# Eight small weight products turned round: weights as the stationary side

## What was changed

All eight units go to TensorE, and their sides are exchanged: 128 x 128 blocks of the weights are the stationary side and the two columns of `CS` move. Eight matmuls in a row add up 128 features, two such groups make a unit, and the result lies in columns at once. The copies to `ROWS`, the turning matmuls and VectorE's 16 sums for unit 3 are gone. TensorE's order is now: units 0 to 3, the norm of the context tokens, units 4 to 7. The first unit of swiglu weights is loaded ahead of units 4 to 7 instead of behind unit 7.

```diff
--- before.py
+++ after.py
@@ -51,8 +51,6 @@
 DVE_UNIT = 23
 FIRST_UNITS = NF + 1
 ADA_ORDER = (0, 4, 1, 5, 2, 6, 3, 7)
-ADA_DVE = (3,)
-ADA_PE = tuple(n for n in range(8) if n not in ADA_DVE)
 ADA_CTX = 20
 ADA_SUMS = (18, 14, 14, 14) + (11,) * 7 + (8, 12, 12, 12, 11)
 NRING = 6
...
+        def ada_bank(n):
+            return PS[n if n < NRING else n - 4]
...
-                    n = a - 8
-                    if n in ADA_DVE:
-                        sp.wait_ge(s_adv, ADA_DVE.index(n) + 1)
-                    else:
-                        sp.wait_ge(s_ada, ADA_PE.index(n) + 1)
+                    sp.wait_ge(s_col, a - 8 + 1)
...
                 sp.dma_start(dst, src).then_inc(s_const, 16)
             ada(1)
             tokens_in(0)
-            for n in range(2, 8):
+            ada(2)
+            ada(3)
+            unit(first_source(0), 1)
+            for n in range(4, 8):
                 ada(n)
-            unit(first_source(0), 1)
             unit(first_source(1), 0)
             ada(8)
...
-            def ada_rows(n):
-
-                r = ADA_PE.index(n)
-                dve.wait_ge(s_ada, r + 1)
-                dve.tensor_copy(ROWS[:, r % 2, :], PS[r % 4][0:2, 0:UC]).then_inc(s_rows, 1)
-
-            def ada_mods(n):
-                a, ps = ADA_ORDER[n], PS[ADA_PE.index(n) % 4] if n in ADA_PE else None
-                src = PS[6][:, 16 + 4 * (n % 4):20 + 4 * (n % 4)] if ps is None else ps[:, UC:UC + 4]
+            def first_mods(n):
+
+                a = ADA_ORDER[n]
                 dve.wait_ge(s_col, n + 1)
-                dve.tensor_tensor(MODS[:, bass.ts(a, 2), :], src.rearrange("p (t s) -> p t s", t=2), BA[:, bass.ts(a, 2), :],
-                                  ALU.add).then_inc(s_mods, 1)
+                dve.tensor_tensor(MODS[:, bass.ts(a, 2), :], ada_bank(n)[:, 0:4].rearrange("p (t s) -> p t s", t=2),
+                                  BA[:, bass.ts(a, 2), :], ALU.add).then_inc(s_mods, 1)
...
-            ada_rows(0)
+            first_mods(0)
+            first_mods(1)
+            first_gain(0)
             add_squares(0, 0)
-            ada_rows(1)
-            ada_mods(0)
+            first_mods(2)
+            first_mods(3)
+            first_gain(1)
             norm_mean(0, 0)
-            for n in range(16):
-                ada_sum(n)
-            ada_rows(2)
-            ada_mods(1)
-            first_gain(0)
             norm_diagonal(0, 0)
             dve.wait_ge(s_exp, 1)
             dve.tensor_scalar(LG[:, :], LG[:, :], -1.0, None, ALU.mult).then_inc(s_lg, 1)
-            ada_rows(4)
-            ada_mods(2)
             dve.wait_ge(s_rb, J[0, 0] + 1)
             for k in range(KT):
                 scaled(0, 0, k)
-            ada_mods(3)
-            first_gain(1)
-            ada_rows(5)
-            ada_mods(4)
-            ada_rows(6)
-            ada_mods(5)
+            first_mods(4)
+            first_mods(5)
             first_gain(2)
             block_low(0)
-            ada_rows(7)
-            ada_mods(6)
-            ada_mods(7)
+            first_mods(6)
+            first_mods(7)
             first_gain(3)
...
             def first_columns(n):
 
-                r = ADA_PE.index(n)
-                pe.wait_ge(s_rows, r + 1)
+                pe.wait_ge(s_first[n], 16)
+                if n >= NRING:
+                    pe.wait_ge(s_mods, n - 4 + 1)
                 for t in range(2):
-                    ins = pe.matmul(PS[r % 4][:, UC + 2 * t:UC + 2 * t + 2], ROWS[:, r % 2, t * P:(t + 1) * P],
-                                    ID[0:2, 0:2], start=True, stop=True)
+                    for k in range(KT):
+                        ins = pe.matmul(ada_bank(n)[:, 2 * t:2 * t + 2], AW[n][:, k, t * P:(t + 1) * P], CS[:, k, :],
+                                        start=(k == 0), stop=(k == KT - 1))
                 ins.then_inc(s_col, 1)
...
-            def first_product(n):
-
-                r = ADA_PE.index(n)
-                pe.wait_ge(s_first[n], 16)
-                if r >= 4:
-                    pe.wait_ge(s_mods, ADA_PE[r - 4] + 1)
-                for k in range(KT):
-                    ins = pe.matmul(PS[r % 4][0:2, 0:UC], CS[:, k, :], AW[n][:, k, :], start=(k == 0), stop=(k == KT - 1))
-                ins.then_inc(s_ada, 1)
-
             pe.wait_ge(s_cs, 1)
-            first_product(0)
-            pe.wait_ge(s_const, 16 * 6)
-            first_product(1)
-            first_columns(0)
-            first_product(2)
+            for n in range(4):
+                first_columns(n)
             norm_sum(0, 0)
-            first_columns(1)
-            first_product(4)
-            first_columns(2)
             norm_scale(0, 0)
-            pe.wait_ge(s_ms, J[0, 0] + 1)
-            ctx_columns(3, 0)
-            first_product(5)
-            first_columns(4)
-            first_product(6)
-            first_columns(5)
-            first_product(7)
-            first_columns(6)
-            first_columns(7)
-            pe.wait_ge(s_mods, 6)
```

More of the change, by code:

```diff
@@ L121, in ada_sums_done @@
 def ada_sums_done(p):
-    return 16 * len(ADA_DVE) + sum(ADA_SUMS[:max(0, p + 1)])
+    return sum(ADA_SUMS[:max(0, p + 1)])
 def ada_units_done(p):
-    return 8 - len(ADA_DVE) + ada_sums_done(p) // 16
+    return 8 + ada_sums_done(p) // 16
 def sums_count(a):
-    return min(a, ADA_CTX - 1) - 8 + len(ADA_DVE) + 1 + 2 * max(0, a - ADA_CTX + 1)
+    return min(a, ADA_CTX - 1) - 8 + 1 + 2 * max(0, a - ADA_CTX + 1)
 def layer(nc, x, ctx, c2, ada_units, w_units, w2_units, b_ada, norm_g, final_g, decay, ws, bs, cosine, sine, consts, powers, ident, out):
@@ L182, in layer @@
         AS = at("AS", [P, 3, 2, UC], F32, R + 24576)
-        ROWS = at("ROWS", [2, 2, UC], F32, R + 30720)
         XCB = at("XCB", [P, KT, CTX], F32, R + 32768)
@@ L281, in layer @@
         s_cs = sem("silu_c_ready")
-        s_ada = sem("ada_product_ready")
-        s_rows = sem("ada_rows_copied")
         s_asum = sem("ada_sum_chain")
@@ L1277, in ada_sum @@
                 j, k, v = n // 16, n % 16 // 2, n % 2
-                a = ADA_DVE[j] if j < len(ADA_DVE) else 8 + j - len(ADA_DVE)
+                a = 8 + j
                 if n % 16 == 0:
@@ L1281, in ada_sum @@
                     if j >= 3:
-                        e = j - 3
-                        dve.wait_ge(s_col, 1 + (ADA_DVE[e] if e < len(ADA_DVE) else 8 + e - len(ADA_DVE)))
+                        dve.wait_ge(s_col, a - 3 + 1)
                 dst, w, c = AS[:, j % 3, v, :], AW[a % 8][:, k, :], CS[:, k, v:v + 1]
@@ L1886, in latent_columns @@
                 ins.then_inc(s_col, 1)
-            def first_product(n):
-                r = ADA_PE.index(n)
-                pe.wait_ge(s_first[n], 16)
-                if r >= 4:
-                    pe.wait_ge(s_mods, ADA_PE[r - 4] + 1)
-                for k in range(KT):
-                    ins = pe.matmul(PS[r % 4][0:2, 0:UC], CS[:, k, :], AW[n][:, k, :], start=(k == 0), stop=(k == KT - 1))
-                ins.then_inc(s_ada, 1)
-            pe.wait_ge(s_cs, 1)
-            first_product(0)
-            pe.wait_ge(s_const, 16 * 6)
-            first_product(1)
-            first_columns(0)
-            first_product(2)
+            pe.wait_ge(s_cs, 1)
+            for n in range(4):
+                first_columns(n)
             norm_sum(0, 0)
-            first_columns(1)
-            first_product(4)
-            first_columns(2)
             norm_scale(0, 0)
-            pe.wait_ge(s_ms, J[0, 0] + 1)
-            ctx_columns(3, 0)
-            first_product(5)
-            first_columns(4)
-            first_product(6)
-            first_columns(5)
-            first_product(7)
-            first_columns(6)
-            first_columns(7)
-            pe.wait_ge(s_mods, 6)
+            for n in range(4, 8):
+                first_columns(n)
             def ctx_gate_up(p):
```

## The program it belongs to

```python
m_x = split(silu(c) @ w_ada + b_ada, 9)        # w_ada: 1024 x 9216
m_c = split(silu(c_ctx) @ w_ada + b_ada, 9)
x   = x   + 0.5 * m_x[2] * swiglu(modulate(rmsnorm(x,   g0), m_x[0], m_x[1]), w1, w2)
ctx = ctx + 0.5 * m_c[2] * swiglu(modulate(rmsnorm(ctx, g0), m_c[0], m_c[1]), w1, w2)
...                                            # mixer, second swiglu, final rmsnorm
```

## Where the time went without the edit

| | before |
|---|---|
| time, median of 3 runs | 2191.95 us (2185.79 to 2193.21) |
| the profiled execution: time, span | 2189.39 us, 2187.6 us |
| mean granted TensorE clock | 0.981 |
| TensorE (PE) busy | 2098.4 us, 96% |
| VectorE (DVE) busy | 1542.5 us, 71% |
| chain that ended last, share of PE | 83% |
| first `ctx_gate_up` matmul starts at | 44.68 us |

### One profiled run, no edit

One profiled execution on the slowest core, in us unless ns is written; L12 is line 12 of the kernel. 1 busy time (PEld: TensorE's weight loads), 2 busy tenths in 40 slices (PEclk: granted clock), 3 DMA queues, 4 the chain that ended last, 5 costly groups with the idle time before them and its releaser, 6 DMA issues.

```text
span 2187.6 us, 28755 instructions
## 1 busy us (share of the span) xinstructions
PE 2098.4 (96%) x10408; PEld 1753.2 (80%) x10408; DVE 1542.5 (71%) x2198; ACT 680.3 (31%) x1063; POOL 742.8 (34%) x452
## 2 busy tenths in 40 slices
PE   8999999999999999989999967898999999999997
PEld 4999978888888888778888866676888888888886
DVE  4987687777777777676353465579777777777767
ACT  4234433223232232273212111235323223232322
POOL 1000054444343443253322121365434444343431
PEclk9999999999999999989999989899999999999998
DMA  7964320111101111131010423320110111101112
GB/s 304 351 242 145 126 74 33 58 58 58 58 29 58 58 58 58 68 120 60 12 47 18 147 96 113 111 97 28 58 58 29 58 58 58 58 29 58 58 39 77
DMA packets 37321, 181.35 MB, mean 83 GB/s; under 512 B 4352, under 2 KB 5632, under 8 KB 22912
## 3 DMA queue, kind: packets, MB, share of 16 engines
q1 hardware_dynamic: 37248, 180.35, 22.9%
HBM read 175.09 MB, written 5.24 MB: 82 GB/s over the span
## 4 chain that ended last, share of the span: by engine, by line
PE 83%; DVE 11%; ACT 3%; issue 2%; DMA 1%; POOL 1%; DVEq 0%; SPq 0%; ACTq 0%
PE PS L1837 13%; PE PS L1839 12%; PE PS L1838 12%; PE PS L1997 12%; PE PS L1998 12%; PE PS L1999 12%; PE PS L1940 3%; DVE AS L1309 2%; DVE X L1465 1%; PE PS L1895 1%; DVE ACC L1172 1%; DVE V L1773 1%; PE PS L2192 1%; ACT HH L797 1%; DMA AW<-w_units 1%
## 5 line engine op out<-in xcount | busy, mean ns | idle before, releaser
L1465 DVE SCALAR_TENSOR_TENSOR X<-PS,GATE,X 128x512 f32<-128x512 f32 x704 | 484.3, 745 | 182.9 <-PE PS L1839 182.9
L642 POOL TENSOR_TENSOR WVL<-WR,WVH 128x512 fp32r<-128x512 f32 x168 | 238.4, 1430 | 561.7 <-ACT WVH L853 560.9
L1837 PE MATMUL PS<-PXH,W2H 128*128 128x512 f32 x672 | 264.9, 394 | 5.3 <-DVE X L1465 5.3
L1997 PE MATMUL PS<-HH,WVH 128*128 128x512 f32 x672 | 264.4, 393 | 0.0
L1998 PE MATMUL PS<-HL,WVH 128*128 128x512 f32 x672 | 263.9, 393 | 0.0
L1839 PE MATMUL PS<-PXH,W2L 128*128 128x512 f32 x672 | 263.8, 393 | 0.0
L1838 PE MATMUL PS<-PXL,W2H 128*128 128x512 f32 x672 | 262.5, 391 | 0.0
L1999 PE MATMUL PS<-HH,WVL 128*128 128x512 f32 x672 | 262.3, 390 | 0.0
L642 POOL TENSOR_TENSOR WVL<-ST,WVH 128x512 fp32r<-128x512 f32 x125 | 185.7, 1486 | 80.2 <-ACT WVH L853 79.9
L1837 PE MATMUL PS<-HH,WH 128*128 128x512 f32 x416 | 168.7, 406 | 0.9 <-POOL HL L633 0.7
L616 POOL TENSOR_TENSOR WL<-WR,WH 128x2048 fp32r<-128x2048 f32 x20 | 91.9, 4596 | 216.4 <-ACT WH L776 216.4
(11 more groups left out here) (258 smaller groups left out, 4418.7 us busy)
## 6 DMA issues: line engine op xcount, KB each, us to landing
WR<-w_units SPq DMA_DIRECT2D x89, 1024.0 KB, 5.4
W2R<-w_units SPq DMA_DIRECT2D x44, 512.0 KB, 3.5
AW<-w_units SPq DMA_DIRECT2D x32, 512.0 KB, 4.3
AW<-ada_units SPq DMA_DIRECT2D x12, 1024.0 KB, 13.2
W2RB<-w_units SPq DMA_DIRECT2D x22, 512.0 KB, 3.6
AW<-w_units SPq DMA_DIRECT2D x8, 1024.0 KB, 6.7
X<-x SPq DMA_DIRECT2D x2, 2048.0 KB, 9.9
out<-OUT SPq DMA_DIRECT2D x2, 1024.0 KB, 4.2
```

The lines of the kernel that those rows point to most:

```text
L642: pool.tensor_tensor(WVL[:, slot], src, WVH[:, slot].bitcast(F32), ALU.subtract).then_inc(s_wl, 1)
L1465: dve.scalar_tensor_tensor(xv, y_bank(n)[:, :], GATE[:, 2 * f, d, 0:1], xv, ALU.mult, ALU.add).then_inc(s_fyd, 1)
L1837: pe.matmul(dst, wh, xh, start=first, stop=False)
L1997: pe.matmul(bank[:, :], wh, xh, start=first, stop=False, skip_group_check=True)
```

## Forecast, written ahead of the run

TensorE was taken to bound the kernel; 6.4 us, eight units at 54.5 us and some 3.5 us of norm start the gate-and-up product at 64.5 us, 20 us later, passed on nearly whole: 2211 us, range 2203 to 2218 us.

## Timing with the edit

New time over old: 1.0087, so slower.

The kernel became slower: 2208.94 us (median of 4 runs, 2207.92 to 2212.29) against 2189.39 us (median of 4 runs, the three of the table before and one more, 2185.79 to 2193.21), a ratio of 1.0087 with a 95% interval of 1.0074 to 1.0100.

What follows compares the result with a forecast made beforehand.

Steps and rivals of the forecast that it cites:

- TensorE bounds the stage, and a shift of the first swiglu reaches the end nearly whole: From the first gate-and-up product on: TensorE full, 50.00 of 50.00 us in a stretch, no slack to absorb a later start.
- Almost without a pause: Old kernel's eight modulation units: TensorE was said to work through them nearly without idling, from 6.4 us to 44.7 us.
- the sum of the new stage: Start of the gate-and-up product: 6.4 us before the units, 54.5 us for eight, some 3.5 us between, giving 64.5 us.
- Two columns behave like one, and the clock is never raised: Eight units: two-column matmuls expected to act like the 128x1 stream at the kernel's end, clock staying low, 0.213 us a record.
- the 24 records that the prediction put ahead of it: One-column matmuls at the old kernel's end, said to take 3.11 us before the granted clock fell.
- the half that it gave to the stream: Last half of 2160 to 2170 us in the old kernel, said to be spent on 128x1 matmuls with TensorE busy throughout.
- A unit takes 32 records of 0.213 us, 54.5 us for eight: Modulation units after the change: 32 records each instead of 16, at the low-clock pace, 6.8 us a unit.
- The norm between them takes some 3.5 us, the first swiglu starts at 64.5 us: Between units four and five: norm sum, mean, power, diagonal and scale, some 3.5 us; gate-and-up product then starts 20 us later.
- The first swiglu product starts at the low clock, 1 to 2 us lost, and about 1 us of waits goes away: First gate-and-up product: 1 to 2 us lost to the low clock, about 1 us of its waits for the tokens removed.
- Earlier loads are worth nothing while TensorE is late: Weight loads moved forward in the change: claimed to bring no gain because TensorE reaches their use late.
- The way to no slowdown: Units: two-column matmuls raise the clock, about 3.6 us a unit, start near 41 us, 2188 us; within 0.3% given 0.10.
- the forecast's alternative: Same case of two-column matmuls raising the clock in the units: 2188 us, within 0.3% of before; that outcome given 0.10.

## Afterwards

### Why the prediction was right

The main cause: the eight units' matmuls, with the weights stationary and only two columns moving, run at TensorE's low clock throughout (0.213 us for a record, where one with two columns took 0.104 us while the clock was up), so that a unit takes 6.8 us where a product with 256 moving columns took 3.62 us and its turning 0.60 us. The first swiglu starts at 64.21 us instead of 44.68 us, and TensorE, busy for all of 50.00 us in a stretch of that stage (150 to 200 us), has nothing to take up the 19.5 us. When the same weight blocks moved 128 columns, the clock rose and the kernel took 2188.26 us, against 2192.37 us for the kernel before beside it.

Point by point:

- *TensorE bounds the stage, and a shift of the first swiglu reaches the end nearly whole.* Right for a shift of this size. It was 19.5 us at its start, 19.7 us at the last `ctx_down`, the second product of the first swiglu on the context tokens (283.22 against 263.51 us), and the medians differ by 19.6 us. Small shifts were not passed on so exactly: with twelve dense matmuls placed ahead of the units the start was 1.8 us earlier, and that lead was gone at 961 us. "Almost without a pause" left out a wait of 2.56 us of the old stage and the slow product behind it (5.73 us); the sum of the new stage doesn't use them.
- *Two columns behave like one, and the clock is never raised.* Right, and then shown. The evidence ahead of the change was the end of the old kernel, where the granted clock fell to 0.50 while TensorE, busy for all of 10.00 us, spent about half of them on one-column matmuls. That evidence was read loosely. A mean of 0.87 over 10 us at the levels 1.00 and 0.50 leaves 2.6 us at the low one, so the fall lies near 2167.4 us, inside the 24 records that the prediction put ahead of it; and two records with 512 columns (2.05 us from 2168.13 us on) stand in the half that it gave to the stream. The 0.213 us that the sum uses come from the 16 records behind the fall. With dense matmuls placed ahead of the units, the clock was up when they began (15 records in 1.56 us), then fell, and stood at 0.50 while TensorE was busy for 4.00 of 4.00 us with two-column matmuls.
- *A unit takes 32 records of 0.213 us, 54.5 us for eight.* The two groups of four took 27.3 and 27.2 us, 54.5 together.
- *The norm between them takes some 3.5 us, the first swiglu starts at 64.5 us.* It took 3.57 us (33.47 to 37.04), and the start was at 64.21 us.
- *The first swiglu product starts at the low clock, 1 to 2 us lost, and about 1 us of waits goes away.* Both were put too small. 28 records lie 0.21 us apart instead of 0.11, which is 2.8 us lost. The waits for the tokens, the 0.94 us wait ahead of the first `ctx_down` and the restarts behind them are gone, about 2.5 us together. That the two nearly cancel was luck: from the first gate-and-up matmul to the first `ctx_down` it was 13.61 us before (44.68 to 58.29) and 13.89 us after (64.21 to 78.10).
- *Earlier loads are worth nothing while TensorE is late.* The runs agree, but don't test it alone. With the sides put back and all else as changed, the early load among it, the kernel took 2196.20 us, a ratio to before of 1.0018 (1.0009 to 1.0028): the rest of the change is no gain by itself. Nor does the time show that VectorE was busy 8.2 us less after the change (1534.3 against 1542.5 us).
- *The way to no slowdown: the clock is raised, start near 41 us, 2188 us.* It didn't happen with two columns. With 128 columns it did: a start at 40.04 us and 2188.26 us, a ratio of 0.9976 (0.9962 to 0.9989). So the forecast's alternative was rightly priced, and it was the low clock that held back the arrangement without row copies: with it up, the kernel is 4.1 us faster than before.

The Trainium skill, in the page "TensorE: Matmul & The Clock Gate", section "Part 1: The HAM clock gate (the "warmup" mystery)", says that "the default state is throttled, and activity releases the throttle". The runs here agree: with 128 columns the first records came 0.21 us apart and the later ones 0.105. They add that a TensorE that the profile shows as busy was not enough: with dense matmuls placed ahead of the units it was busy for 6.00 of 6.00 us on two-column matmuls (14 to 20 us), and the granted clock stood at 0.50.

### What to carry to other kernels

Before turning a small product round so that the weights are stationary, ask what the moving side will be: a long stream of weight loads with one or two columns behind each ran at half the clock here, and left the next stage to start at it too. Such a stream that stays can be given repeated columns; here 128 columns in place of two did not lengthen the records and gave 24 us of start back. No width between 2 and 128 was run, so how few columns would do is open. Look for a stretch of the same shape elsewhere in the old trace, as at the end of this kernel, before trusting a count of matmuls.

### What the runs showed of the hardware

A granted clock that falls under a fully busy TensorE was seen when twelve dense matmuls ran ahead of the two-column ones: 0.84 in the mean from 6 to 10 us, then 0.50 with 4.00 of 4.00 us busy. Repeating two columns to 128 by a broadcast operand did not lengthen the records: 0.105 us each at the full clock and 0.21 us at the low one, where two columns took 0.104 and 0.213 us. And the clock column can't be trusted at the start of an execution: it stood at 1.00 from 59 to 66 us of the changed kernel, with 34 records in 7.00 us, and at 0.50 in the kernel with the dense matmuls ahead, with the same 34 records.
